# A hybrid diffusion step on one core: the router reads the residual, modulation moves to ACT, and the expert loop's first places, spin products and head are rearranged

**Profile.** One profiled execution on the slowest core, in us unless ns is written; L12 is line 12 of the kernel. 1 busy time (PEld: TensorE's weight loads), 2 busy tenths in 40 slices (PEclk: granted clock), 3 DMA queues, 4 the chain that ended last, 5 costly groups with the idle time before them and its releaser, 6 DMA issues.

```text
span 1559.1 us, 21504 instructions
## 1 busy us (share of the span) xinstructions
PE 1503.3 (96%) x7870; PEld 721.7 (46%) x7871; DVE 610.9 (39%) x1815; ACT 316.4 (20%) x535; POOL 0.2 (0%) x4
## 2 busy tenths in 40 slices
PE   9999999999899999999999899999999999999997
PEld 4554555554354444343343455555344444344433
DVE  4535666424314222321333357744222323332333
ACT  4412222112010110110010248723111011111011
POOL 0000000000000000000000000000000000000000
PEclk9989999999999999999999999999999999999999
DMA  9537767763969999999978701445899999999992
GB/s 340 192 120 287 267 255 254 280 278 149 388 273 403 428 423 428 428 423 426 429 330 341 246 40 54 161 163 216 330 422 428 424 428 425 416 429 425 424 416 116
DMA packets 67712, 495.31 MB, mean 318 GB/s; under 512 B 4608, under 2 KB 21264, under 8 KB 28368
## 3 DMA queue, kind: packets, MB, share of 16 engines
q1 hardware_dynamic: 66048, 489.33, 76.8%
q10 hardware_dynamic: 1616, 5.33, 1.1%
HBM read 493.06 MB, written 1.58 MB: 317 GB/s over the span
## 4 chain that ended last, share of the span: by engine, by line
PE 81%; DMA 8%; DVE 6%; ACT 3%; issue 1%; ACTq 0%; DVEq 0%; SPq 0%
PE PS L851 79%; DMA halves<-in_moe_w 8%; PE PS L855 2%; DVE xc L1882 1%; ACT hT L581 1%; DVE halves L1700 0%; DVE misc L1700 0%; DVE halves L1691 0%; DVE halves L1693 0%; ACT hT L834 0%; DVE halves L1519 0%; DVE halves L1692 0%; ACT halves L645 0%; ACT halves L747 0%; ACT h L646 0%
## 5 line engine op out<-in xcount | busy, mean ns | idle before, releaser
L851 PE MATMUL PS<-halves,hT 128*64 128x512 f32 x3072 | 670.1, 595 | 11.5 <-DMA halves<-in_moe_w 9.2
L851 PEld LDWEIGHTS PS<-halves,hT 128*64 128x64 f32 x3072 | 218.3, 137 | 444.7 <-issue 428.6
L851 PE MATMUL PS<-hT,halves 128*128 128x384 f32 x640 | 217.2, 495 | 0.1
L851 PE MATMUL PS<-halves 128*32 128x512 f32 (+5 forms) x928 | 193.9, 509 | 1.8 <-ACT halves L544 0.7
L851 PEld LDWEIGHTS PS<-hT,halves 128*128 128x128 f32 x640 | 120.6, 192 | 99.9 <-issue 21.0
L1962 DVE COPY misc<-PS 64x512 f32<-64x512 f32 x32 | 21.9, 684 | 317.5 <-PE PS L851 317.5
L851 PEld LDWEIGHTS PS<-halves 128*128 128x128 f32 (+2 forms) x928 | 96.6, 158 | 84.5 <-issue 44.4
L1882 DVE SCALAR_TENSOR_TENSOR xc<-PS,MOD,xc 128x128 f32<-128x128 f32 x336 | 112.3, 409 | 13.8 <-PE PS L851 11.8
L851 PE MATMUL PS<-stack,h 128*128 128x128 f32 x768 | 93.8, 280 | 5.8 <-issue 4.8
L851 PEld LDWEIGHTS PS<-stack,h 128*128 128x128 f32 x768 | 89.8, 195 | 18.5 <-issue 17.0
L618 ACT ACTIVATE hT<-PS 128x512 f32<-128x512 f32 x32 | 19.1, 597 | 311.7 <-PE PS L855 311.7
(11 more groups left out here) (240 smaller groups left out, 1036.3 us busy)
## 6 DMA issues: line engine op xcount, KB each, us to landing
halves<-in_moe_w SPq DMA_DIRECT2D x192, 2048.0 KB, 18.1
halves<-in_ada_w SPq DMA_DIRECT2D x48, 1024.0 KB, 6.5
halves<-in_hy_w_in SPq DMA_DIRECT2D x12, 1024.0 KB, 5.2
halves<-in_rg_w_in SPq DMA_DIRECT2D x4, 2048.0 KB, 19.1
halves<-in_hy_w_out SPq DMA_DIRECT2D x4, 1024.0 KB, 9.4
halves<-in_rg_w_out SPq DMA_DIRECT2D x2, 2048.0 KB, 10.2
halves<-in_rg_wa SPq DMA_DIRECT2D x1, 2048.0 KB, 8.3
halves<-in_rg_wx SPq DMA_DIRECT2D x1, 2048.0 KB, 12.2
```

Of the source, the lines that this page charges most:

```text
L851: return nc.tensor.matmul(out, lhsT, rhs, start=start, stop=stop)
```

**Old kernel.**

| what | value |
|---|---|
| median of three runs | 1556.87 us |
| profiled execution: its own time / its span | 1560.89 us / 1559.1 us |
| granted TensorE clock, mean | 0.99 |
| PE / PEld busy | 1503.3 us (96%) / 721.7 us (46%) |
| DVE / ACT busy | 610.9 us (39%) / 316.4 us (20%) |
| chain that ended last, shares | PE 81%, DMA 8%, DVE 6%, ACT 3%, issue 1% |
| HBM read | 493.06 MB, 317 GB/s over the span |

**Reference program.**

```python
x = x + g1 * m                                   # m: the mixer's output
h = rms_norm(x, p['norm_moe'][i]) * (1 + sc2) + sh2
x = x + g2 * moe_ffn(h, p['router_w'], p['router_bias'], p['moe_w1'][i], p['moe_w3'][i], p['moe_w2'][i])

def moe_ffn(h, router_w, router_bias, w1, w3, w2):
    xf = h.reshape(n_tok, dim)
    scores = jax.nn.softmax((xf @ router_w).astype(jnp.float32), axis=-1)
    sel = scores + router_bias
    ...      # best group by the sum of its two best, then the two best experts in it: idx
    gates = jnp.take_along_axis(scores, idx, axis=-1)
    gates = gates / jnp.sum(gates, axis=-1, keepdims=True)
    ...      # every token goes to its two experts
        return (jax.nn.silu(xblk @ w1[e]) * (xblk @ w3[e])) @ w2[e]
    ...      # the two outputs of a token, times its gates, are added
```

**Change tried.**

- The router product takes the residual and not the modulated channels: the router's weights are multiplied by the modulation's scale, once for each stream (`rw_mod`), and the shift's part is a product of its own (`bias_col`). The norm's factor is multiplied in afterwards, on `pre`. The transposition and the sum over four column groups become products with `fold`.
- ACT modulates all 8 channels ahead of the experts (before: 5, and VectorE 3), 4 before the exponential and 4 after it; the token tiles come in another order (`TOKEN_ORDER`).
- `rankm` holds ranks plus one, and 0 where an expert isn't chosen; the iotas begin at 1. The first two `pick` matrices are made straight from it, one instruction each. The gates' weights are worked out after that.
- The spin products and the wait ahead of them in the first pair of the loop are taken out, and there are 4 spin products ahead of the loop where there were 8, beside those of the norm, of which 3 before the router become 2 after it.
- TensorE's loop is built with `head_slot={PE: 0}`, which begins it at a fetch block.

```diff
@@ -84,8 +85,9 @@
     for name, a in (("earlier_rows", np.triu(np.ones((P, P)), 1)), ("all_rows", np.ones((P, P)))):
         put(name, (a.astype(np.float32).view(np.uint32) >> 16).astype(np.uint16).view(np.float32))
     put("ones", np.ones((P, 32)))
-    put("iota_base", np.tile(np.arange(BASE), (P, 1)))
-    put("iota_extra", np.tile(np.arange(EXTRA), (P, 1)))
+    put("iota_base", np.tile(np.arange(BASE) + 1, (P, 1)))
+    put("iota_extra", np.tile(np.arange(EXTRA) + 1, (P, 1)))
+    put("fold", np.tile(np.eye(32)[:, 0:NE], (4, 1)))
     put("desc", np.tile(NE - np.arange(NE), (P, 1)))
     put("limits", np.tile(BASE + EXTRA * np.arange(NX), (P, 1)))
     lag = []
@@ -348,6 +365,8 @@
         chosen = misc[:, 1728:1760].bitcast(BF16)
+        bias_col = misc[:, 1792:1794]
+        rw_mod = misc[:, 2304:2304 + 2 * KD * 32].rearrange("p (s k e) -> p s k e", s=2, k=KD)
         earlier_rows, all_rows = const("earlier_rows").bitcast(BF16), const("all_rows").bitcast(BF16)
         def cut(region, at, n):
@@ -591,7 +610,8 @@
                     table(ACT.Sqrt)
                 squares(tag, NORM_ORDER[tag], sem, value)
                 norm_root(tag)
-                modulate(tag)
+                if tag % 2 == 0:
+                    modulate(tag, range(BY_ACT))
             def expert_layer(l):
                 with act.Fori(0, NE // UNROLL) as group:
@@ -804,20 +824,24 @@
                 norm(2 * l + 1, "x_upd", 8 * l + 1)
-                def token_tile(i):
-                    act.wait_ge(S("tok_mm"), before("tok_mm", l) + i + 1)
+                def token_tile(n):
+                    i = TOKEN_ORDER[n]
+                    act.wait_ge(S("tok_mm"), before("tok_mm", l) + n + 1)
                     a.activation(h[:, i // 2, i % 2 * HALF:i % 2 * HALF + HALF].rearrange("p (k c) -> p k c", k=4),
                                  PS[:, 2 + i, :].rearrange("p (c k) -> p k c", k=4), ACT.Copy).then_inc(S("tok"), 1)
+                act.wait_ge(S("bias_mm"), l + 1)
+                a.activation(bias_col, PS[:, 4, 0:2], ACT.Copy).then_inc(S("bias_ev"), 1)
+                act.wait_ge(S("raw_mm"), l + 1)
+                a.activation(pre[:, 0, :], PS[:, 5, 0:N], ACT.Copy).then_inc(S("raw_ev"), 1)
                 table(ACT.Exp)
-                act.wait_ge(S("rt_mm"), before("rt_mm", l) + 1)
-                a.activation(pre[:, 0, :], PS[:, 0, 0:N], ACT.Copy).then_inc(S("rt_ev"), 1)
-                token_tile(0)
+                modulate(2 * l + 1, range(4))
                 act.wait_ge(S("rt_max"), before("rt_max", l) + 1)
                 a.activation(rt(0), rt(0), ACT.Exp).then_inc(S("rt_exp"), 1)
-                for i in range(1, 6):
-                    token_tile(i)
+                modulate(2 * l + 1, range(4, KD))
+                for n in range(6):
+                    token_tile(n)
                 for i, bank in enumerate(TOKEN_BANKS):
                     act.wait_ge(S("xT_mm"), before("xT_mm", l) + i + 1)
                     a.activation(xT[:, i, :, :], PS[:, bank, :].rearrange("p (c m) -> p c m", m=P), ACT.Copy) \
@@ -986,21 +1010,23 @@
             def channel_ready(tag, k):
                 if k < BY_ACT:
-                    pe.wait_ge(S("hT_act"), before("hT_act", tag) + k + 1)
+                    pe.wait_ge(S("hT_act"), turned_act(tag) + k + 1)
                 else:
-                    pe.wait_ge(S("hT_dve"), before("hT_dve", tag) + k - BY_ACT + 1)
+                    pe.wait_ge(S("hT_dve"), turned_dve(tag) + k - BY_ACT + 1)
             def norm_ready(tag):
-                pe.wait_ge(S("hT_act"), before("hT_act", tag + 1))
-                pe.wait_ge(S("hT_dve"), before("hT_dve", tag + 1))
+                pe.wait_ge(S("hT_act"), turned_act(tag + 1))
+                pe.wait_ge(S("hT_dve"), turned_dve(tag + 1))
             def norm(tag):
                 norm_sums(tag)
-                if tag == 1:
-                    pe.wait_ge(S("v_in"), 16)
-                spin(1, bank=3)
-                norm_spread(tag)
-                spin(2, bank=3)
+                if tag % 2:
+                    router_raw(tag // 2)
+                    norm_spread(tag)
+                else:
+                    spin(1, bank=3)
+                    norm_spread(tag)
+                    spin(2, bank=3)
             def in_tile(ct):
                 w = piece(("in", ct // 2)).rearrange("p (k n) -> p k n", k=8)
@@ -1146,22 +1172,39 @@
                     last = tr(PS[:, 2 + i, P * c:P * c + P], hT3[:, 4 * half + c, P * t:P * t + P])
                 last.then_inc(S("tok_mm"), 1)
-            def router(l):
-                pe.wait_ge(S("rw_in"), 16)
+            def router_raw(l):
+                pe.wait_ge(S("rw_mod"), l + 1)
                 for kk in range(2):
                     for j in range(4):
-                        channel_ready(2 * l + 1, j + 4 * kk)
-                        last = mm(PS[32 * j:32 * j + 32, 0, 0:N], rw[:, j + 4 * kk, :], hT3[:, j + 4 * kk, :],
+                        last = mm(PS[32 * j:32 * j + 32, 4, 0:2], rw[:, j + 4 * kk, :], MOD[:, l, 8 * SH2 + j + 4 * kk, :],
                                   kk == 0, kk == 1)
-                last.then_inc(S("rt_mm"), 1)
-                token_tile(l, 0)
+                last.then_inc(S("bias_mm"), 1)
+                for s, cs in streams:
+                    for kk in range(2):
+                        for j in range(4):
+                            last = mm(PS[32 * j:32 * j + 32, 5, cs], rw_mod[:, s, j + 4 * kk, :], xc[:, j + 4 * kk, cs],
+                                      kk == 0, kk == 1)
+                last.then_inc(S("raw_mm"), 1)
+
+            def router(l):
+                pe.wait_ge(S("bias_ev"), l + 1)
                 pe.wait_ge(S("rt_ev"), before("rt_ev", l) + 1)
                 for t in range(NT):
-                    last = tr(PS[:, 1, P * t:P * t + P], pre[:, 0, P * t:P * t + P])
+                    s = 0 if t == 0 else 1
+                    out = PS[:, 6, NE * t:NE * t + NE]
+                    mm(out, bias_col[:, s:s + 1].broadcast_to([P, P]), const("fold"), True, False)
+                    last = mm(out, pre[:, 0, P * t:P * t + P], const("fold"), False, True)
                 last.then_inc(S("rt_mm"), 1)
-                for i in range(1, 6):
+                if l == 0:
+                    pe.wait_ge(S("v_in"), 16)
+                spin(2)
+                for n, i in enumerate(TOKEN_ORDER):
+                    if n in (0, 3):
+                        pe.wait_ge(S("hT_act"), turned_act(2 * l + 1) + 4 * (i % 2) + 4)
+                    if 2 + i == 6:
+                        pe.wait_ge(S("rt_max"), before("rt_max", l) + 1)
                     token_tile(l, i)
-                spin(5)
+                spin(1)
                 pe.wait_ge(S("rt_mask"), before("rt_mask", l) + 1)
                 mask = e3(chosen[:, 0:3 * NE])
                 mm(PS[:, 1, 0:4 * NE], earlier_rows, chosen, True, False)
@@ -1169,7 +1212,7 @@
                     out = PS[:, 1, NE * (u + 1):NE * (NT + 1)].rearrange("p (t e) -> p t e", e=NE)
                     last = mm(out, all_rows, mask[:, u:u + 1, :].broadcast_to([P, NT - u, NE]), False, u == NT - 1)
                 last.then_inc(S("rt_mm"), 1)
-                spin(3)
+                spin(1)
                 pe.wait_ge(S("tok"), before("tok", l + 1))
             def chunk(rows, c):
@@ -1276,7 +1319,7 @@
                             passed(passes_done, bank)
                         combine(COMBINE[i][0], bank)
-                with pe.Fori(0, NE // UNROLL) as group:
+                with nc.Fori(0, NE // UNROLL, engines=[PE], head_slot={PE: 0}) as group:
                     for r in range(UNROLL):
                         e = group * UNROLL + r
                         extra = pe.value_load(counts_i[0:1, bass.ds(e, 1)], min_val=0, max_val=NX)
@@ -1308,9 +1351,6 @@
                         else:
                             with pe.If(group > 0):
                                 spread(l, group, done + extra, 0, 4)
-                            with pe.If(group < 1):
-                                passed(done + extra, 0)
-                                spin(2)
                         pe.wait_ge(S("hid"), before("hid", l) + e + 1)
                         passed(done + extra, 2)
                         for c in range(4):
@@ -1449,16 +1489,15 @@
                 dve.wait_ge(S("rms"), tag + 1)
                 v.reciprocal(rs, rs).then_inc(S("rinv"), 1)
-            def norm_apply(tag):
+            def norm_apply(tag, ks):
                 if tag % 2 == 0 and tag:
                     dve.wait_ge(S("acc_done"), ADDED + before("acc_done", tag // 2))
                 dve.wait_ge(S("rb_mm"), tag + 1)
-                for k in range(KD):
+                for k in ks:
                     v.tensor_tensor(hT3[:, k, :], xc[:, k, :], PS[:, 1, 0:N], ALU.mult).then_inc(S("nrm"), 1)
             def modulate(tag):
-                l = tag // 2
-                sh = SH2 if tag % 2 else SH1
```

(76 more changed lines are left out.)

**Forecast.** A serial routing chain holds TensorE ahead of a loop whose later part is DMA-bound. 2 x (5.8 chain + 1.5 loop - 1.0 clock) = 12.6 us saved gives 1544.3 us, range 1537 to 1552.

**After the run.** The kernel now needs 1.0% less time.

| kernel | median | runs |
|---|---|---|
| before | 1556.89 us | 1553.04 to 1560.88, 4 runs |
| changed | 1543.11 us | 1538.52 to 1546.08, 4 runs |

The ratio is 0.9899 with a 95% interval of 0.9874 to 0.9923: faster by 1.0%. The two medians differ by 13.8 us (0.9%), beside 12.6 us forecast; the interval is 7.6 us wide, so this difference is known to about 4 us. The profiled execution of the changed kernel took 1538.52 us, with a span of 1536.7 us and a mean granted clock of 0.993.

The account below looks back on a forecast made before the run.

Parts of the forecast that it names:

- The forecast of 5.7 to 5.9 us a layer: Routing chain up to the gather: earlier exponential, fewer steps from ranks to picks and less waiting for gates together save this.
- The router on the residual: Routing chain: logits less their maximum come 4.5 us earlier, but ACT's fourth channel lets the exponential start only 3.8 us earlier.
- Gate weights, column copies and the second rank step leave the chain: After the selection on VectorE: ranks to picks fall from 2.0 us to about 0.6, and 0.5 us of waiting for gates goes.
- A loop that starts earlier: Expert loop, both layers: TensorE frees slots in order, so an earlier start moves the DMA-bound stretch earlier by as much.
- The ring is full and the DMA idle meanwhile: While the routing chain holds TensorE: weight ring full, DMA idle (2 GB/s in the loop's first 10 us), later saturated at 424 GB/s.
- The loop gives 1.5 us a layer: Loop's first pair and return: removing two unread products (1.98 us) and an issue gap (2.53 us) counts for 1.5 us a layer.
- the clock takes 1 us a layer back: TensorE: the clock may drop when fewer spin products run, so 1 us a layer is given back.
- The way to slower: TensorE idle twice for some 2.5 us, clock halves, gather and first products double, ACT's token tiles late: 1562 us; slower 0.04.

**Why the prediction was right, and which of its terms were off.**

**The main cause is the shorter chain from the last residual update to the first gather: 22.57 us before and 16.77 and 16.75 us after, 11.6 us in the two layers, of a measured gain of 13.8 us.** 3.87 us a layer of it come from the router, which multiplies the raw residual, and 1.9 us from the places, which are made with fewer steps. The forecast of 5.7 to 5.9 us a layer was met, with 5.80 and 5.82 us. A spin product below is one whose result nothing reads, and a dip a stretch in which TensorE's granted clock falls from 1.00 to 0.50.

- *The router on the residual lets the exponential start 3.8 us earlier, since ACT's fourth channel holds it and not the logits.* Measured 3.87 us in the first layer's trace: the logits less their maximum were ready at 344.11 us, and ACT went from the fourth channel to the exponential at 345.04 us. With the old router, modulation and token tiles put back, and one spin product behind the ranks, the chain was 3.87 and 3.90 us longer and the kernel took 1551.08 us, 8.0 us more than the changed one.
- *Gate weights, column copies and the second rank step leave the chain: 1.4 us from ranks to picks and 0.5 us of waiting.* The sum held, 1.9 us, but its parts were off: ranks to gather went from 2.03 to 1.02 us (1.0 us, not 1.4; the two picks take 0.63 us together and TensorE starts 0.15 us behind them), and the wait ahead of the ranks from 1.02 to 0.11 us (0.9 us, not 0.5). With the places put back and TensorE kept busy the kernel took 1546.58 us, 3.5 us more, for a chain longer by 3.65 us in the two layers together.
- *A loop that starts earlier moves the DMA-bound stretch earlier by as much.* For a delay it is shown by a run: with the chain longer by 19.95 us in all, the time grew by 19.5 us. For the change itself the traces show it: from the second pair's gather to the eighth's the second layer took 339.70 us before and after, and the first layer 370.60 and 370.43 us.
- *The ring is full and the DMA idle meanwhile.* This reading was wrong for the chain and right for what follows it. The DMA refilled the ring at over 400 GB/s during nearly all of the chain and stood still only between about the gather and the first slot that the loop freed. The step above holds since the refill was done before the loop freed its first slot. In the second layer that pause shrank from about 10 to about 5 us (an estimate from the DMA shares of pieces of 2 us), so a further gain of more than about 5 us there could meet a refill that is not done; no run tried it.
- *The loop gives 1.5 us a layer, by its spin products and the issue gap, and the clock takes 1 us a layer back.* These are the terms that were mis-sized. Without the two spin products the next 96 products start 1.05 us sooner after the loop's start in the first layer and 1.69 us in the second, but TensorE was idle in their place, the clock fell to half, and these 96 took 22.52 and 22.32 us and not 20.82: the clock took back 1.7 and 1.5 us. From the loop's start to the next pair's gather the profiled executions had 57.74 and 42.33 us with the products and 58.33 and 42.30 us without. With the products put back the kernel took 1544.34 us, 1.2 us more than the changed one, inside the uncertainty, beside the 1.0 us that the two terms add up to. The issue gap at the loop's first return did not answer to the head at a fetch block: 2.53 and 2.23 us before, 2.03 and 2.41 us after, and 1.92 to 2.75 us in the other kernels with that head. The head by itself was not tried. The loop's start even lost a little, which the forecast left out: gather to loop took 5.53 us in both layers before, 5.97 and 5.74 us after.
- *The way to slower (the clock at half under gather and first products, for 10 us or more).* It did not come in this kernel: gathers took 5.60 us in both layers. A dip fell at 341 to 345 us (granted clock 0.65), on spin products off the path, and the longest idle time of TensorE in the first layer's chain was 1.43 us, and not twice some 2.5. Ahead of the loop the changed kernel runs four spin products a layer, and the kernel before eleven, with the three of its norm. The mechanism is real: with the old places put back and a gap of 1.99 us ahead of the gather, the first layer's gather took 7.22 us and the kernel 4.8 us more than with the gap filled by two spin products.

The chain's 11.6 us, less 0.65 us at the loop's start, leave 2.8 us of the 13.8 us. The spin products of the loop may account for 1.2 us of them. All of this is inside the uncertainty (the ratio's interval is 7.6 us wide), and the rest was not traced to a cause.

**What to carry to other kernels.**

In this kernel each microsecond taken from a serial chain ahead of a DMA-bound loop came off the time once, because the ring of weights was full again before the loop freed its first slot. So look first how long the DMA stands still between its refill and the loop (about 10 us in the second layer before, about 5 us now): that is the room for shortening the chain. Then read the chain milestone by milestone. Work that only keeps TensorE busy has to be sized anew whenever the chain beside it changes: too much of it becomes the bound (three products held back a gather whose inputs had been ready for 1.5 us), too little lets the clock fall (two products in a 2 us gap made the kernel 4.8 us faster). Compare segments of traces between two milestones, and take spans only from many runs: here the clock alone moved one kernel's time over 12.8 us.

**What the runs showed of the hardware that was not expected.**

- Short idle times of TensorE, none of them over 1 us, can be followed by a dip (0.82 and 0.87 us in the changed kernel's first pair), but need not be. Six of the kernels run the loop's first pair without its spin products. In the first layer all six had these two idle times; the next 96 products took 20.82 us in two of them (no dip) and 22.52 us in four. In the second layer an issue gap of 2.0 to 2.5 us and a wait of 0.87 us stood there; the 96 products took 20.82 us once, 22.3 to 22.4 us twice and 23.4 to 23.5 us three times. So where TensorE is the bound a dip cost 1.5 to 1.7 or 2.6 to 2.7 us.
- The same idle time can go either way. Behind the first layer's last pair TensorE waited 2.50 us in both kernels, and the next 32 products took 9.35 us in one and 7.09 us in the other. With the old places and three spin products TensorE was idle for 2.1 us in 348 to 352 us, and the clock stayed at 1.00 in that stretch and the next two.
- A spin product costs nothing until it doesn't fit: three of them took 2.82 us, and a chain shorter by 1.9 us a layer gained 0.54 us.
- An issue gap of 1.9 to 2.75 us came at the loop's first return in each layer and not later: from the second return on the pairs follow each other by 53.68 us in both kernels, where there is no extra pass and no wait for weights. In the second layer, where the first pair has no extra pass, another such gap stood inside that pair (2.35 us before, 2.01 us after).
